# The output norm's reciprocal root moved from ScalarE and VectorE to VectorE alone

**Trace summary.** One profiled execution on the slowest core, in us unless ns is written; L12 is line 12 of the kernel. 1 busy time (PEld: TensorE's weight loads), 2 busy tenths in 40 slices (PEclk: granted clock), 3 DMA queues, 4 the chain that ended last, 5 costly groups with the idle time before them and its releaser, 6 DMA issues.

```text
span 1206.5 us, 23345 instructions
## 1 busy us (share of the span) xinstructions
PE 1185.1 (98%) x9189; PEld 1167.6 (97%) x9189; DVE 876.8 (73%) x1434; ACT 518.0 (43%) x1141; POOL 241.3 (20%) x190
## 2 busy tenths in 40 slices
PE   9999999999999999998999999999999999999997
PEld 9899999999999999998999999999999999999996
DVE  4988576664658657698777879887988575577675
ACT  6665655644141554555222232222222245455542
POOL 1000010101011000000022348655864020000011
PEclk9999999999999999998999999999999999999998
DMA  9421101005664343352344566668766286675466
GB/s 297 125 82 35 36 19 38 18 1 76 86 97 99 90 141 96 99 150 70 106 150 158 172 217 218 214 209 260 236 218 209 87 255 197 212 252 179 154 147 117
DMA packets 174012, 169.56 MB, mean 141 GB/s; under 512 B 23144, under 2 KB 126456, under 8 KB 173376
## 3 DMA queue, kind: packets, MB, share of 16 engines
q1 hardware_dynamic: 171728, 164.56, 46.2%
q0 software_dynamic: 2176, 3.52, 1.9%
HBM read 116.50 MB, written 52.58 MB: 140 GB/s over the span
## 4 chain that ended last, share of the span: by engine, by line
PE 86%; DVE 8%; DMA 2%; issue 2%; ACT 2%; SPq 0%; ACTq 0%; DVEq 0%
PE pair L1852 34%; PE pair L1892 18%; PE pair L1594 16%; PE pair L1811 7%; PE pair L1724 3%; PE pair L1669 2%; PE pair L1684 1%; PE pair L1688 1%; DMA mix<-x_cols_dram 1%; PE pair L1706 1%; DMA raw<-w_in_dram 1%; PE pair L1740 1%; DVE w_lo L2300 1%; DVE act_lo L1971 1%; PE pair L1783 1%
## 5 line engine op out<-in xcount | busy, mean ns | idle before, releaser
L1852 PE MATMUL pair<-act_hi,w_hi 128*128 128x258 f32 x704 | 200.6, 285 | 4.7 <-DVE p_small L2450 4.7
L1852 PE MATMUL pair<-act_hi,w_lo 128*128 128x258 f32 x704 | 200.0, 284 | 0.0
L1852 PE MATMUL pair<-act_lo,w_hi 128*128 128x258 f32 x704 | 200.0, 284 | 0.0
L1892 PE MATMUL pair<-a_ring,w_hi 128*128 128x258 f32 x1056 | 189.7, 283 | 0.6 <-DVE mix L2510 0.4
L1594 PE MATMUL pair<-act_hi,w_hi 128*128 128x344 f32 x528 | 176.6, 335 | 0.6 <-DVE w_lo L1966 0.5
L1594 PE MATMUL pair<-act_hi,w_lo 128*128 128x344 f32 x528 | 168.7, 320 | 0.0
L1594 PE MATMUL pair<-act_lo,w_hi 128*128 128x344 f32 x528 | 168.4, 319 | 0.0
L1892 PEld LDWEIGHTS pair<-a_ring,w_hi 128*128 128x128 f32 x1056 | 162.5, 189 | 1.6 <-DVE mix L2510 0.9
L1120 ACT ACTIVATE w_hi<-rawx 128x512 fp32r<-128x512 f32 (+3 forms) x100 | 69.6, 696 | 197.0 <-PE pair L1852 83.8
L1852 PE MATMUL pair<-s_hi,w_lo 128*128 128x258 f32 x528 | 149.3, 283 | 0.0
L1852 PE MATMUL pair<-s_hi,w_hi 128*128 128x258 f32 x528 | 149.2, 283 | 0.0
(11 more groups left out here) (333 smaller groups left out, 2642.9 us busy)
## 6 DMA issues: line engine op xcount, KB each, us to landing
raw<-w_up_dram SPq DMA_DIRECT2D x26, 512.0 KB, 5.1
a_in<-h_sums SPq DMA_DIRECT2D x44, 258.0 KB, 3.3
rawx<-w_gate_dram SPq DMA_DIRECT2D x22, 512.0 KB, 4.9
w_quarter<-w_down_dram SPq DMA_DIRECT2D x44, 256.0 KB, 3.8
w_sums<-w_quarter SPq DMA_DIRECT2D x44, 256.0 KB, 4.4
rawx<-w_sums SPq DMA_DIRECT2D x44, 256.0 KB, 3.8
raw<-w_in_dram SPq DMA_DIRECT2D x18, 512.0 KB, 4.2
h_scratch<-mix SPq DMA_DIRECT2D x23, 258.0 KB, 2.1
```

Source lines behind the costliest of these rows:

```text
L1852: mm = pe.matmul(pair[psum_pair(n)][:, s, 0:QW], a[:, r, half + k, :], b, start=(k == 0 and i == 0), stop=(k == 3 and i == 2))
L1892: mm = pe.matmul(dpair(mt)[:, s, 0:a.shape[1]], b[:, cut], a, start=(m == 0 and n == 0), stop=(m == HALVES - 1 and n == 2))
```

**Starting point.**

| | before |
|---|---|
| time, median of 3 runs | 1213.62 us (1212.05 to 1215.26) |
| profiled execution: its time / span in the trace | 1208.37 / 1206.5 us |
| TensorE busy | 1185.1 us, 98% of the span |
| VectorE busy | 876.8 us, 73% |
| ScalarE busy | 518.0 us, 43% |
| granted TensorE clock, mean | 0.994 |
| one head's Sqrt on ScalarE (128x8) | 0.30 us, x4 |
| one head's reciprocal, then scale by 0.25, on VectorE (128x8) | 0.20 and 0.17 us, x4 |
| table loads of ScalarE at the line of the roots | 1.28 us each, x4 |

**Computes.**

```python
o, S_new = _hgrn2_scan(qr, log_f, kr, ir, S0)
o = o * lax.rsqrt(jnp.mean(o * o, axis=-1, keepdims=True) + EPS) * rec_norm.astype(F32)
o = o.reshape(B, T, REC_VWIDTH) * jax.nn.silu(rg.astype(F32))
mix = jnp.concatenate([a, o], axis=-1).astype(x.dtype) @ w_out
```

**Change tried.** The new `quarter_root` takes the sums of squares, forms 16 times their mean plus 16 EPS, and finds its reciprocal root (which holds the factor 0.25) on VectorE alone: the bits of the number are shifted right by one and taken from a constant, and three Newton steps of three operations each follow. These are twelve dependent operations on 128x8 for a head and on 32x1 for the sample rows. ScalarE's Sqrt of both places is gone, with the reciprocals, the scale, and the semaphore `o_std`. ScalarE's squares of a later head now wait until VectorE has used the sums of the head before.

```diff
+ROOT_BITS = 0x5F3759DF
...
+    onewt = small("onewt", [P, NBLK])
...
                 if step[0] == "o":
                     act.wait_ge(sem("o_mm"), h + 1)
+                    if h:
+                        act.wait_ge(sem("o_norm"), h)
                     for c in range(NBLK):
 
                         ins = act.activation(ast[:, c, :], BL[c // 4][:, P * (c % 4):P * (c % 4) + P], ACT.Square,
                                              accum_out=oss[:, c:c + 1])
                     ins.then_inc(sem("o_ss"), 1)
-
-                    root(ostd[:], oss[:], 1.0 / (4 * RD), "o_ss", h + 1).then_inc(sem("o_std"), 1)
...
                     act.activation(px[0:n, :], BP[0:n, 0:P], ACT.Square, accum_out=sst[0:n, 5:6]).then_inc(sem("so_act"), 1)
-                    root(sst[0:n, 6:7], sst[0:n, 5:6], 1.0 / (4 * RD), "so_act", 1).then_inc(sem("so_act"), 1)
...
+        def quarter_root(sums, mean, out, part):
+
+            then(dve.tensor_scalar(mean, sums, 4.0 / RD, 16 * EPS, ALU.mult, ALU.add))
+            then(dve.tensor_scalar(out.bitcast(I32), mean.bitcast(I32), 1, None, ALU.logical_shift_right))
+            then(dve.tensor_scalar(out.bitcast(I32), out.bitcast(I32), -1, ROOT_BITS, ALU.mult, ALU.add))
+            for _ in range(3):
+                then(dve.tensor_tensor(part, out, out, ALU.mult))
+                then(dve.scalar_tensor_tensor(out=part, in0=part, scalar=-0.5, in1=mean, op0=ALU.mult, op1=ALU.mult))
+                then(dve.scalar_tensor_tensor(out=out, in0=part, scalar=1.5, in1=out, op0=ALU.add, op1=ALU.mult))
...
                 if step[0] == "on":
-                    dve.wait_ge(sem("o_std"), h + 1)
-                    then(dve.reciprocal(orstd[:], ostd[:]))
-
-                    then(dve.tensor_scalar(orstd[:], orstd[:], 0.25, None, ALU.mult))
+                    dve.wait_ge(sem("o_ss"), h + 1)
+                    quarter_root(oss[:], ostd[:], orstd[:], onewt[:])
...
-                    dve.wait_ge(sem("so_act"), 2)
-                    then(dve.reciprocal(sst[0:n, 7:8], sst[0:n, 6:7]))
-                    dve.tensor_scalar(px[0:n, :], BP[0:n, 0:P], sst[0:n, 7:8], 0.25, ALU.mult, ALU.mult).then_inc(sem("so_norm"), 1)
+                    dve.wait_ge(sem("so_act"), 1)
+                    quarter_root(sst[0:n, 5:6], sst[0:n, 6:7], sst[0:n, 7:8], sst[0:n, 4:5])
+                    dve.tensor_scalar(px[0:n, :], BP[0:n, 0:P], sst[0:n, 7:8], None, ALU.mult).then_inc(sem("so_norm"), 1)
```

**After the run.** Change in run time: +0.25%.

The changed kernel took 1214.03 us (median of 19 runs, 1211.14 to 1218.32), the kernel before 1211.44 us in the same number of runs beside it (1208.21 to 1215.91). The ratio is 1.0025, with a 95% interval of 1.0015 to 1.0036: of 1211.44 us that is 3.0 us more (1.8 to 4.4); the two medians alone lie 2.6 us apart. The change is slower by about a quarter of a per cent, clear of noise.

The account below looks back on a forecast made before the run. The prediction took TensorE to bound the kernel where the change acts, so only its waits for the norm count. Its terms, -0.9 + 0.3 + 1.5 = +0.9 us, gave 1214.5 us, range 1211 to 1217.5.

Parts of the forecast that it names:

- The forecast of 1214.5 us: Whole kernel: range 1211 to 1217.5 us; chances 0.06 faster by over 0.3%, 0.83 within, 0.11 slower.
- The sample rows as the dear part: Sample rows' root behind the fourth head's on VectorE: rows ready about 410.75 us, TensorE asks at about 409.2, +1.5 us.
- The first head's wait of 0.9 us: TensorE's wait at the first head's transposes: vanishes as ScalarE runs some 2.9 us ahead, -0.9 us.
- The second and third heads: Their normalized blocks come about 0.3 us later, but have room, so nothing is added to the sum.
- The fourth head's +0.3: Fourth head's blocks come about 0.3 us later and feed TensorE directly: +0.3 us.
- One small operation every 0.19 us: VectorE's root chain: twelve dependent operations, each starting 0.19 us after the one before, about 2.3 us a root.
- The danger named: Operations nearer 0.3 us: VectorE falls behind in the last gate units, first head's gain lost, about 1218.5 us.

**Why the prediction named the right place and too small a sum.**

The main cause of the slower kernel is the sample rows' root: a chain of twelve small operations on VectorE, behind the fourth head's chain, for which TensorE stands still. With the sample rows' half of the change alone the kernel took 1.0024 of the time before, with the heads' half alone 0.9998. With both roots in one chain, so that only the second chain is missing, it took 1.0005, and with nine more operations in the sample rows' chain 1.0042. In the traces this place accounts for 1.98 us of late rows and, where the wait stood empty, 0.91 us of lost clock behind it.

- **The forecast of 1214.5 us (1211 to 1217.5), most likely within 0.3%.** The measured 1214.03 us and 0.25% lie inside both. But the sum behind it was +0.9 us, and the measured difference is 3.0 us (1.8 to 4.4). That the time itself came out within 0.5 us is luck: the forecast started from 1213.62 us, the median of three runs, where the kernel before measured 1211.44 us in 19 runs beside the changed one, and this error of 2.2 us made up for a sum that was 2.1 us too small. The direction and the place were right; three terms of the sum were mis-sized, and one was missing.
- **The sample rows as the dear part, at +1.5 us because their root stands behind the fourth head's on VectorE.** Right in mechanism. The rows were scaled 2.0 us later, and VectorE read the next unit of the projection 1.98 us later; TensorE waited 1.3 us for the rows and 0.3 us for that unit. The forecast counted TensorE's wait for the rows only, not the unit reading behind it on the same engine.
- **The missing term: the clock behind the wait.** In the profile after, TensorE was busy for 0.77 us of the 2 us from 414 to 416 us, and then ran at half clock, 1.2 GHz, from about 417 to 420 us; 0.91 us of delay were added there. With the wait filled by five unused matmuls the rows came as late as in the change (1.98 us), the clock stayed at 1.00, nothing was added behind, and the kernel took 1.0014 (1.0001 to 1.0027). The trace shows this split; the times don't resolve it, as the interval overlaps that of the change. How often the clock falls there stays open: over its 19 runs the change has a mean granted clock of 0.9927, the kernel before 0.9928 over 33 runs beside the experiments, so the kernel before loses clock as well, at other places or in other runs. With the heads' root alone moved the mean was 0.9938 beside those 33, and with the wait lengthened by nine operations 0.9913 against 0.9928; the long empty wait costs clock over many executions, and why the clock came out higher with the heads' half alone no run shows.
- **The first head's wait of 0.9 us, expected to vanish because ScalarE, without the Sqrt and two table loads, would run 2.9 us ahead.** The step that failed: 0.98 us of wait stayed, and the gain was 0.47 us. Two sizes were off. Of ScalarE's 2.9 us 0.47 went at once, for ScalarE, now early, had to wait that long for TensorE's attention blocks (in the trace after its next copy starts at 215.34 us behind that wait); VectorE's step before the root waits for ScalarE, and so VectorE reached the root only 2.46 us earlier (that step started at 218.11 us instead of 218.02 + 2.55, the delay that the execution had by then). And the root itself took 2.43 us where the reciprocal and the scale took 0.44, so 1.99 us of the 2.46 were spent again on the same chain. The forecast credited the engine that was relieved and wrote no charge beside it for the engine that took the work; by its own figures (2.9 less 2.3, plus 0.4) about 1.0 us would have been left, just enough. TensorE came to this wait about as much earlier as VectorE did, so the wait itself is as long as before.
- **The second and third heads, put at nothing because they had room.** Wrong: they added 0.23 and 0.46 us, for before TensorE took their blocks with only tenths of a microsecond to spare; after, its weight loads waited 0.30 and 0.29 us for them. The fourth head's +0.3 was right (0.36).
- **One small operation every 0.19 us, so about 2.3 us for a root.** Right: 0.20 us from one start to the next on 128x8, 0.18 on 32x1. The operations last 0.17 and 0.15 us, almost regardless of the size. The Trainium skill, "VectorE: DVE Perf Modes", section "The TRN2 errata", speaks of a fixed cost per instruction, measured at about 150 cycles of 0.96 GHz, which would be 0.16 us (an estimate from that page); the trace agrees, with 0.17 and 0.15 us.
- **The danger named, operations nearer 0.3 us each and about 1218.5 us,** did not come; the forecast gives no sum for that figure.

The profiled executions lie 9.6 us apart, and 5.2 us of it belong to single executions: 2.5 us before the change acts, 1.5 us from a fall of the clock at 314 us, 1.2 us about a meeting of VectorE and GpSimd at 367 us. A fall of the clock at that place and a delay of about 1 us at 368 us were also in the trace of the kernel that has the heads' norm as before.

**What to carry to other kernels.**

Moving work off a full engine is worth only what the receiving engine's chain leaves of it: charge the new chain's length, operation by operation, to the same wait that the relief was credited with. Several small roots that come due together belong in one chain, as more columns of one tile, since an operation on nine columns costs what one on eight does (0.17 us each here). And read the second consumer behind a delayed engine: here the next unit's reading was late by the same 2 us as the rows.

**What the runs showed of the hardware.**

A wait of TensorE of about 2 us in all could cost it more than the wait: behind it the clock was at half for some 3.4 us in the change (the windows from 416 to 422 us at 0.70, 0.50 and 0.95) and for about 6.8 us with the wait made 1.6 us longer (0.80, then three windows at 0.50). Where unused matmuls filled the wait it stayed at 1.00.

VectorE and GpSimd held each other up for most of an operation where they met. In the trace after, GpSimd's scaling of the sample states started 0.04 us before VectorE's multiplication, which then took 2.94 us instead of 1.23:

```profile
367.00 1.90 POOL L1054 TENSOR_TENSOR st<-st,f_s 128x1024 f32<-128x1024 f32 x1 [8.03 <-DMA st<-state_hgrn_dram]
367.04 2.94 DVE L2108 TENSOR_TENSOR hqk<-hqk,hg 128x1024 f32<-128x1024 f32 x1
```

In the trace before both started at 362.81, and GpSimd was the one that took longer (2.97 us). The Trainium skill, "SBUF — State Buffer", section "SBUF: two separate sides", calls it an exclusive lock that the first to start holds for its whole instruction; the trace after agrees: VectorE's 2.94 us hold the 1.86 us that GpSimd's operation, at work until 368.90 us, still had to run.
